# Chunk matrices of two 64-token chunks as quarter-array products, and a reordered router, in a two-layer hybrid trunk

## The diff under test

The masked 128x128 matrices become [128, 64] tiles: partitions 0 to 63 hold one chunk's block, 64 to 127 the other's. Every product of such matrices becomes two matmuls of 64 rows and 64 columns, on the array's first and last quarter; masks, copies and adds work on half as many columns. Products that end in other partitions (W^T, the outputs) are made for one half of the rows, then, behind a wait for their end, for the other (`row_half`). GLA's pairs fit one bank for a head group, so their two parts become one. In the router the 8 router columns are held stationary and the tokens streamed, and the logits turned back by two small transposes; the norm is summed as in the other layers (ones held, 256 columns streamed, the sum in every partition), its scale turned to a column by two one-row matmuls; the queues, the first turned tokens and the softmax's exponential change places.

```diff
+            def row_half(ins):
+                halves[0] += 1
+                ins.then_inc(S("row_half_done"), 1)
+                pe.wait_ge(S("row_half_done"), halves[0])
...
             def pairwise (one of four):
-                        a = lhs[g * HD:(g + 1) * HD, p, t * P:(t + 1) * P]
-                        b = rhs[g * HD:(g + 1) * HD, p, t * P:(t + 1) * P]
-                        last = mm(bank[2 + g][:, m * P:(m + 1) * P], a, b, start=True, stop=True)
+                        for q in range(2):
+                            a, b = (x[g * HD:(g + 1) * HD, p, t * P + q * CH:t * P + (q + 1) * CH] for x in (lhs, rhs))
+                            last = mm(bank[2 + g][rows_of[q], m * CH:(m + 1) * CH], a, b, start=True, stop=True)
...
             def invert_product (the updates and the solve alike):
-                        last = mm(bank[2 + g][:, m * P:(m + 1) * P], ML[:, g, m, :], X[:, g, m, :], start=True,
-                                  stop=True)
+                        for r in rows_of:
+                            last = mm(bank[2 + g][r, m * CH:(m + 1) * CH], ML[r, g, m, :], X[r, g, m, :], start=True,
+                                      stop=True)
...
             def rwkv_solve_nv (W^T; the outputs of RWKV and GLA alike):
-                for g in range(2):
-                    for m, (t, p) in enumerate(hm):
-                        c = p * P + g * HD
-                        last = mm(bank[5][g * HD:(g + 1) * HD, p * T + t * P:p * T + (t + 1) * P],
-                                  tokm[:, 0, t, c:c + HD], Y[:, g, m, :], start=True, stop=True)
+                for q, r in enumerate(rows_of):
+                    for g in range(2):
+                        for m, (t, p) in enumerate(hm):
+                            c = p * P + g * HD
+                            at = p * T + t * P + q * CH
+                            last = mm(bank[5][g * HD:(g + 1) * HD, at:at + CH], tokm[r, 0, t, c:c + HD], Y[r, g, m, :],
+                                      start=True, stop=True)
+                    if q == 0:
+                        row_half(last)
...
             def route():
-                    for t in range(NT):
-                        last = mm(bank[4 + t][:, 0:NE], hT[:, k, t * P:(t + 1) * P], rts[:, k, :], start=(k == 0),
-                                  stop=(k == KB - 1))
+                    last = mm(bank[4][0:NE, 0:T], rts[:, k, :], hT[:, k, :], start=(k == 0), stop=(k == KB - 1))
                 last.then_inc(S("logits_done"), 1)
-                for t in range(NT):
-                    for k in range(KB):
-                        if t == 0 and k % 2 == 0:
-                            pe.wait_ge(S("sq_ready"), 12 + k // 2 + 1)
-                        last = mm(bank[2][:, t:t + 1], uT[:, k, t * P:(t + 1) * P], ones[:, 0:1], start=(k == 0),
-                                  stop=(k == KB - 1))
+                for k in range(KB):
+                    if k % 2 == 0:
+                        pe.wait_ge(S("sq_ready"), 12 + k // 2 + 1)
+                    if k == 4:
+                        pe.wait_ge(S("logits_taken"), 1)
+                        for t in range(NT):
+                            last = nc.tensor.transpose(bank[5][:, t * NE:(t + 1) * NE], lgT[:, t * P:(t + 1) * P],
+                                                       ident[0:NE, 0:NE])
+                        last.then_inc(S("logits_done"), 1)
+                    last = mm(norm_bank(3)[:, 0:T], ones, uT[:, k, :], start=(k == 0), stop=(k == KB - 1))
                 last.then_inc(S("norm_summed"), 1)
...
                 (behind the five queue sums)
+                turn_rows(0)
+                pe.wait_ge(S("row_scaled"), 1)
+                for t in range(NT):
+                    last = mm(norm_bank(3)[:, T + t:T + t + 1], rstd[0:1, t * P:(t + 1) * P], ones[0:1, 0:1],
+                              start=True, stop=True)
+                last.then_inc(S("row_turned"), 1)
+                turn_rows(1)
```

More of the change, by code:

```diff
@@ L103 @@
 CCOL, _at = {}, 0
-for _n, _w in (("ident", 128), ("ones", 128), ("strict", 128), ("incl", 128), ("lev", 6 * 128), ("rot", 128),
+for _n, _w in (("ident", 128), ("ones", 128), ("strict", CH), ("incl", CH), ("lev", 6 * CH), ("eye", CH), ("rot", 128),
                ("blk", 128), ("lnw", 384), ("reset", 768), ("freq", 1), ("tri8", 64), ("before", 128),
@@ L119, in constants @@
     j, i = np.arange(P)[:, None], np.arange(P)[None, :]
-    same = j // CH == i // CH
     put("ident", j == i)
     put("ones", np.ones((P, P)))
-    put("strict", (j < i) & same)
-    put("incl", (j <= i) & same)
-    put("lev", np.concatenate([(j >> (n + 1) == i >> (n + 1)) & ((j >> n) % 2 == 0) & ((i >> n) % 2 == 1)
+    cj, ci = j % CH, np.arange(CH)[None, :]
+    put("strict", cj < ci)
+    put("incl", cj <= ci)
+    put("lev", np.concatenate([(cj >> (n + 1) == ci >> (n + 1)) & ((cj >> n) % 2 == 0) & ((ci >> n) % 2 == 1)
                                for n in range(6)], axis=1))
+    put("eye", cj == ci)
     dj, di = j % HD, i % HD
@@ L221, in build_trunk @@
         tmpA, tmpB, tmpC = (tmps[:, i, :, :] for i in range(3))
-        MT, X, ML, Y, T1 = (mats[:, i, :].rearrange("p (a b c) -> p a b c", a=2, b=4) for i in range(5))
+        MT, X, ML, Y, T1 = (mats[:, i, 0:512].rearrange("p (a b c) -> p a b c", a=2, b=4) for i in range(5))
+        rows_of = [slice(q * CH, (q + 1) * CH) for q in range(2)]
         st = sb("st", [P, RP, P])
@@ L280, in build_trunk @@
         hg = nc.alloc_sbuf_tensor_at("hg", [P, KB, T], F32, offset=address["aqk"])
+        lgT, rcol = sttmp[0:NE, :, :].rearrange("p a c -> p (a c)"), negb
         UTOK_BANKS = (0, 1, 6, 7)
@@ L426, in _ @@
                             pool.wait_ge(S("t1_done"), l * 10 + (lev - 2) * 2 + g + 1)
-                        for m in range(4):
-                            last = nc.gpsimd.tensor_tensor(ML[:, g, m, :], MT[:, g, m, :], C("lev", P, lev * P),
-                                                           ALU.mult)
+                        last = nc.gpsimd.tensor_tensor(ML[:, g, :, :], MT[:, g, :, :], C("lev", CH, lev * CH)
+                                                       .unsqueeze(1).to_broadcast([P, 4, CH]), ALU.mult)
                         last.then_inc(S("level_part"), 1)
@@ L435, in _, with norm @@
             mm = nc.tensor.matmul
-            def norm(n, squares=None):
+            def norm(n):
                 for k in range(KB):
                     if k % 2 == 0:
-                        pe.wait_ge(S("sq_ready"), 4 * (n if squares is None else squares) + k // 2 + 1)
+                        pe.wait_ge(S("sq_ready"), 4 * n + k // 2 + 1)
                     last = mm(norm_bank(n)[:, 0:T], ones, uT[:, k, :], start=(k == 0), stop=(k == KB - 1))
                 last.then_inc(S("norm_summed"), 1)
+            halves = [0]
+            def row_half(ins):
+                halves[0] += 1
+                ins.then_inc(S("row_half_done"), 1)
+                pe.wait_ge(S("row_half_done"), halves[0])
             def project(l, u):
@@ L540, in level0 @@
                     for m in range(4):
-                        last = nc.tensor.transpose(bank[4 + g][:, m * P:(m + 1) * P], T1[:, g, m, :], ident)
+                        for r in rows_of:
+                            last = mm(bank[4 + g][r, m * CH:(m + 1) * CH], T1[r, g, m, :], C("eye", CH)[r, :],
+                                      start=True, stop=True)
                     last.then_inc(S("m0_done"), 1)
@@ L564, in invert_update @@
                         for m in range(4):
-                            last = mm(bank[4 + g][:, m * P:(m + 1) * P], Y[:, g, m, :], T1[:, g, m, :], start=True,
-                                      stop=True)
+                            for r in rows_of:
+                                last = mm(bank[4 + g][r, m * CH:(m + 1) * CH], Y[r, g, m, :], T1[r, g, m, :],
+                                          start=True, stop=True)
                         last.then_inc(S("xd_done"), 1)
                     for m in range(4):
-                        last = mm(bank[2 + g][:, m * P:(m + 1) * P], T1[:, g, m, :], Y[:, g, m, :], start=True,
-                                  stop=True)
+                        for r in rows_of:
+                            last = mm(bank[2 + g][r, m * CH:(m + 1) * CH], T1[r, g, m, :], Y[r, g, m, :], start=True,
+                                      stop=True)
                     last.then_inc(S("yd_done"), 1)
@@ L594, in rwkv_solve_c @@
                         c = p * P + g * HD
-                        last = mm(bank[4][:, t * T + c:t * T + c + HD], Y[:, g, m, :], nv[:, t, c:c + HD],
-                                  start=True, stop=True)
+                        for r in rows_of:
+                            last = mm(bank[4][r, t * T + c:t * T + c + HD], Y[r, g, m, :], nv[r, t, c:c + HD],
+                                      start=True, stop=True)
                 last.then_inc(S("c_done"), 1)
@@ L622, in rwkv_scan @@
```

(117 more changed lines are left out.)

40 lines of the change are left out of this document (18 added, 22 removed).

## What the kernel has to compute

```python
def step(state, inp):                      # RWKV-7, token by token
    r_t, w_t, k_t, v_t, a_t, b_t = inp
    sa = jnp.einsum('bhvk,bhk->bhv', state, a_t)
    state = (state * w_t[:, :, None, :] + sa[..., None] * b_t[:, :, None, :]
             + v_t[..., None] * k_t[:, :, None, :])
    return state, jnp.einsum('bhvk,bhk->bhv', state, r_t)
...
causal = jnp.tril(jnp.ones((C, C), dtype=bool))                  # GLA, C = 64
att = jnp.where(causal, jnp.einsum('bnihk,bnjhk->bnhij', q_in, k_in), 0.0)
o_intra = jnp.einsum('bnhij,bnjhv->bnihv', att, v)
...
u = rms_norm(h, ffn_norm_g[layer])                               # router of layer 1
logits = jnp.einsum('bsd,de->bse', u, w_router)
top_val, top_idx = lax.top_k(logits, TOP_K)
gates = jax.nn.softmax(top_val, axis=-1)
```

## Baseline

| | |
|---|---|
| median of 3 runs | 1716.43 us (1713.92 to 1716.71) |
| profiled execution: time, span | 1716.49 us, 1714.7 us |
| TensorE (PE) busy, share of span | 1652.6 us, 96% |
| VectorE (DVE), ScalarE (ACT), GpSimd (POOL) busy | 1258.6, 1007.9, 42.7 us |
| chain that ended last, by engine | PE 94%, DVE 4%, ACT 1% |
| mean granted TensorE clock, share of full | 0.982 |
| 601 to 622 us (inversion, layer 1): PE, DVE, ACT busy | 21.00, 12.78, 2.79 us |
| 622 to 643 us (solve, start of scan): PE, DVE, ACT busy | 19.56, 9.36, 8.62 us |
| 686 to 730 us (router, first expert tiles): PE busy, clock | 42.86 us, 0.84 |
| one DVE add or mask, one ACT copy of a 128x512 chunk tile | 0.69, 0.60 us |

### Its profile

One profiled execution on the slowest core, in us unless ns is written; L12 is line 12 of the kernel. 1 busy time (PEld: TensorE's weight loads), 2 busy tenths in 40 slices (PEclk: granted clock), 3 DMA queues, 4 the chain that ended last, 5 costly groups with the idle time before them and its releaser, 6 DMA issues.

```text
span 1714.7 us, 29381 instructions
## 1 busy us (share of the span) xinstructions
PE 1652.6 (96%) x11822; PEld 1489.8 (87%) x11822; DVE 1258.6 (73%) x1793; ACT 1007.9 (59%) x1584; POOL 42.7 (2%) x85
## 2 busy tenths in 40 slices
PE   5999979999899999999999999999999999999997
PEld 5888869999887787999999999999999999999996
DVE  5745435555555553798988998988998988988996
ACT  3533233433344321677777777777777777777775
POOL 0004000000000310000000000000000000000000
PEclk8998999999999999899999999999999999999999
DMA  6431033454343102599999999999999999999992
GB/s 234 165 118 38 1 110 116 183 183 182 146 161 111 62 1 86 222 373 361 364 345 333 361 355 365 355 348 342 361 361 370 354 340 350 354 360 358 352 363 103
DMA packets 40959, 430.81 MB, mean 251 GB/s; under 512 B 4944, under 2 KB 5072, under 8 KB 6016
## 3 DMA queue, kind: packets, MB, share of 16 engines
q1 hardware_dynamic: 40784, 428.89, 66.9%
q0 software_dynamic: 48, 0.13, 0.1%
HBM read 427.95 MB, written 1.05 MB: 250 GB/s over the span
## 4 chain that ended last, share of the span: by engine, by line
PE 94%; DVE 4%; ACT 1%; issue 0%; DMA 0%; POOL 0%; SPq 0%; DVEq 0%; ACTq 0%
PE bank L943 37%; PE bank L957 18%; PE bank L829 8%; PE bank L469 7%; PE bank L840 4%; PE bank L765 3%; PE bank L456 2%; PE bank L1012 1%; PE bank L569 1%; PE bank L555 1%; PE bank L565 1%; PE bank L441 1%; PE bank L994 1%; PE bank L923 1%; DVE ring_low L1551 1%; PE bank L659 0%
## 5 line engine op out<-in xcount | busy, mean ns | idle before, releaser
L943 PE MATMUL bank<-w_high,x_low 128*96 128x256 f32 x1792 | 502.1, 280 | 0.0
L943 PE MATMUL bank<-w_high,x_high 128*96 128x256 f32 x1792 | 501.2, 280 | 0.5 <-DVE ring_low L1955 0.5
L1955 DVE TENSOR_TENSOR ring_low<-ring,w_high 128x1024 fp32r<-128x1024 f32 x256 | 301.3, 1218 | 26.1 <-ACT w_high L1407 24.9
L943 PEld LDWEIGHTS bank<-w_high,x_high 128*96 128x96 f32 x1792 | 290.3, 162 | 16.3 <-DVE ring_low L1955 0.6
L943 PEld LDWEIGHTS bank<-w_high,x_low 128*96 128x96 f32 x1792 | 290.1, 162 | 0.0
L943 PE MATMUL bank<-ring_low,x_high 128*96 128x256 f32 x1024 | 287.7, 281 | 0.0
L1407 ACT ACTIVATE w_high<-ring 128x1024 fp32r<-128x1024 f32 x256 | 256.1, 1054 | 0.0
L1955 DVE TENSOR_TENSOR lent_low<-lent,w_high 128x1024 fp32r<-128x1024 f32 x192 | 225.6, 1215 | 9.1 <-ACT w_high L1407 9.1
L943 PE MATMUL bank<-lent_low,x_high 128*96 128x256 f32 x768 | 215.7, 281 | 0.0
L1407 ACT ACTIVATE w_high<-lent 128x1024 fp32r<-128x1024 f32 x192 | 192.4, 1056 | 0.0
L943 PEld LDWEIGHTS bank<-ring_low,x_high 128*96 128x96 f32 x1024 | 165.7, 162 | 8.7
(11 more groups left out here) (321 smaller groups left out, 3035.5 us busy)
## 6 DMA issues: line engine op xcount, KB each, us to landing
ring<-in_moe SPq DMA_DIRECT2D x128, 1536.0 KB, 8.6
lent<-in_moe SPq DMA_DIRECT2D x96, 1536.0 KB, 8.7
ring<-in_ffn SPq DMA_DIRECT2D x22, 1536.0 KB, 6.6
ring<-in_w_in SPq DMA_DIRECT2D x18, 1536.0 KB, 6.3
ring<-in_w_out SPq DMA_DIRECT2D x4, 1536.0 KB, 6.1
ring<-in_w_out SPq DMA_DIRECT2D x2, 1024.0 KB, 4.8
cst<-in_const SPq DMA_DIRECT2D x1, 1360.5 KB, 9.3
ring<-in_w_in SPq DMA_DIRECT2D x2, 576.0 KB, 3.6
```

Source lines behind the costliest of these rows:

```text
L943: last = mm(bank[4 + par][0:CAP, 0:2 * P], x_parts[e // 2 % 2][x][:, 4 * q + k, e % 2, :], w[y], start=(q + k + x + y == 0), stop=(q == 1 ...
L1955: tt(half(low_slot(c % MRING), q), half(slot(c % MRING), q), w_high[:, c % 2, q, :], ALU.subtract).then_inc(S("low_ready"), 1)
```

## Measured

New time over old: 0.9944, so faster.

The changed kernel takes 1705.85 us (median of 7 runs, 1704.74 to 1709.96) beside 1716.71 us for the kernel before (7 runs): a ratio of 0.9944, 95% interval 0.9933 to 0.9955. That is about 10 us faster, on the forecast side and inside the range, but little more than half of the forecast 18 us. The seven executions lie in two groups, four at 1704.7 to 1705.9 us with a mean granted clock of 0.974 and three at 1709.0 to 1710.0 us with 0.970 to 0.971, and the profiled one (1709.96 us, span 1708.2 us) is of the second, so that the trace shows 6.5 of the 10 us.

A forecast was written before the change was run, and what follows sets the result against it. The prediction took TensorE to bound the kernel. From 1716.4 us it subtracted 15 for the chunk products (21 saved, 6 given back) and 3 for the router, giving 1698 us, range 1681 to 1713.

The forecast's parts named there:

- TensorE sets the end, so what leaves it is time gained: Whole kernel: TensorE has 94% of the span, so time leaving it is gained if ACT copies and DVE adds still hide.
- The quarters of a pair overlap in part; a quarter of 85 us is saved: Chunk products, both layers: two 64x64x64 matmuls replace each product, on opposite array quarters, saving 21 of about 85 us.
- the rest at 22: Chunk products besides the inversion's three lines (pairwise, first transpose, GLA pairs, solve): taken as some 22 us.
- A fixed time of about 0.08 us a pass would make it slower: Small matmuls limited by fixed time: doubled instructions add some 25 us, router gives 3 back, 1738 us; chance of slower 0.08.
- Latencies coming out from under shorter products, and half waits, cost 6 us: Chunk stage: fixed latencies of DVE adds and ACT copies uncovered, plus three new half waits per layer, cost 6 us.
- the forecast 0.3: Chunk stage: each of the three new half waits was to cost about 0.3 us per layer.
- The router gives 3 us: Router: faster norm sums and turns, less the turned logits, longer wait for picks and turned scale, net 3 us saved.
- the forecast 3.5: Router norm sums: eight broadcast matmuls of 256 columns were to take about 3.5 us instead of 6.96.
- their single streamed column: Router norm sums before the change: their 6.96 us was put down to streaming one column.
- The expert stage only starts earlier: Experts behind the router: limited by TensorE at 4.5 us a tile, so only their start moves earlier.

## Looking back

### Why the prediction was right in direction and range and twice too large

**The main cause.** The change gains by halving TensorE's time in the chunk products, and gives more than half of that back because TensorE, now faster than what feeds it, stands idle in places and is then granted half clock (1.2 GHz) in the work that follows. Shown: with idle places filled by 4 us a layer of matmuls whose results nobody reads, the changed kernel went from 1705.9 to 1690.7 us (full-array matmuls) and 1686.0 us (matmuls on quarters). Filling only the three waits of 0.8 to 0.9 us ahead of the GLA scans gave 1694.1 us.

**Point by point.**

- *TensorE sets the end, so what leaves it is time gained.* Held for the inversion: from the first pairwise product to the first GLA scan 70.3 us became 49.4 over both layers. It did not hold between the GLA scans: the product there went from 1.9 to 1.0 us, the scans still came every 3.58 us, and what left TensorE became a wait.
- *The quarters of a pair overlap in part; a quarter of 85 us is saved.* Too low. The products that were meant add up to 97 us of busy time in the trace before (63.4 + 33.7, where the prediction put the rest at 22) and to 68 us in the trace after, part of it at half clock. At full clock 16 records of 64x64x64 follow in 0.47 us, 29 ns each, where a 128x128x128 pass took 112 to 120 (16 in 1.8 to 1.9 us): half. The three lines of the inversion took 40.6 instead of 63.4 us with part of both at half clock. In the inversion neighbouring matmuls sit on opposite quarters. Where neighbours sit on the same quarter, as in GLA's output after the change, a record took 53 ns (48 in 2.5 us at full clock), and the 24 passes that they replace, with twice the columns streamed, had taken 2.4 us: nothing was gained there. What decides is the quarter and not the rows alone: the pairwise products, whose neighbours have the same 64 rows and the other 64 columns, follow every 29 ns too (32 records in 0.94 us at full clock). The Trainium skill, TensorE: Matmul & The Clock Gate, Part 3 on packing small matmuls, "The mechanism", says that weight loads overlap with matmuls under way only where the row group differs. The trace agrees for the inversion (29 ns, other rows) and for GLA's output (53 ns, same rows), and not for the pairwise products (29 ns, same rows).
- *A fixed time of about 0.08 us a pass would make it slower* (the strongest other side, 1738 us). Ruled out by the same 29 ns.
- *Latencies coming out from under shorter products, and half waits, cost 6 us.* **This is the step that failed.** The waits came, and longer ones: 2.4 us ahead of the token transposes (0.8 before the change), 0.8 to 0.9 us ahead of the second, third and fourth GLA scan (0.4 at most before), because a loop of 3.58 us through VectorE sets the pace of the scans with or without the change. They only fill time that the products left, and a half wait showed as about 0.2 us in GLA's output, against the forecast 0.3. What was not in the sum is the clock behind them. From the first GLA scan to the second chunk of the RWKV scan the two layers took 74.1 us instead of 63.6, and from there to the norm or router 84.1 instead of 79.8: 14.7 us lost where the sum had 6. With both kinds of gap filled the clock was full as far as the solve: the stretch from the last GLA scan to the solve took 4.2 us instead of 7.4, and the first GLA scan came 2.2 us sooner behind the transposes, in each layer. With only the waits at the scans filled, layer 1 ran at full clock from the scans to the router, and the first of the two stretches took 29.7 us in that layer (35.4 in the changed kernel, 31.8 before), the second 40.1 us (41.7 and 39.6). So without the fall of the clock the first stretch is 2 us shorter than before the change, and in the second only 0.5 us is lost at full clock.
- *The router gives 3 us.* Alone it gives more: with the router part by itself the kernel took 1712.9 us, 5.3 below the kernel before, and the whole stretch ran at full clock, 18.5 instead of 22.3 us. In the changed kernel the clock fell at 687 us and stayed low to 702: 20.3 us, and the experts took 1011.2 instead of 1008.5 us. Norm sums took 4.0 us against the forecast 3.5. The prediction laid the 6.96 us of the norm sums before the change to their single streamed column; the granted clock was 0.50 in all of them, so part of it was the clock's. How they would have run at full clock was not measured.
- *The expert stage only starts earlier.* True of its course; its length changed by 2.7 us with the clock at its start.

**Luck in the number.** The products gained more than forecast, and the clock, which was not in the sum, took more than the sum allowed for; the two misses pull in opposite directions. That 1705.9 us lies inside the range does not show the sum to be right: with the gaps filled the same change took 1686.0 us, 31 us below the kernel before.

**How it adds up.** In the profiled execution: -20.9 (inversion) + 10.5 + 4.2 (scan, projection, norm) - 2.1 (router) + 2.7 (experts) - 0.9 = -6.5 us; the median run gained 10. The parts by themselves gained 10.7 us (chunks) and 5.3 us (router).

**What stays open.** In the changed kernel the clock fell at the gather of the tokens. With the router part alone it did not, and neither did it with both parts and the waits at the GLA scans filled (18.5 us for the router, clock 1.00), so the router's new order is not enough to bring it about; what is was not settled. It makes some 4 us between the traces. What sets the length of a fall is open too: behind the same GLA scans of layer 0 the clock was back at full by 184 us with the chunk part alone and at half until about 190 in the changed kernel, and the stretch from the first GLA scan to the second chunk of the RWKV scan took 33.8 us in the one and 38.7 in the other. The 6 us by which the parts are more than the whole are therefore not attributed. A version with the outputs' neighbours on different quarters wasn't tried.

### What to carry to other kernels

Where a change takes time from the busiest engine in a stage that a loop through other engines paces, write down the waits that it uncovers and look at the granted clock behind them, not only at their length: here three waits of 0.8 to 0.9 us were followed by some 10 us at half clock in one layer and some 20 us in the other. Splitting a block-diagonal product into quarters halves its time only where neighbours in program order sit on different quarters of the array. And before a gain is given up as lost, fill the gaps with matmuls that nobody reads: it is a short experiment and here it was also the better kernel.

### What the hardware showed that was not expected

- More work made the kernel faster: about 4 us of unread matmuls a layer took 15 us (full array) to 20 us (quarters) off.
- Three rounds of the scan with waits of 0.76, 0.76 and 0.93 us were followed by some 10 us at half clock in layer 1; with these waits filled the clock stayed full there. With them filled in layer 0, but the longer wait ahead of the transposes left open, it still fell later, from about 174 us. Behind a wait of 2.4 us, with three of 0.8 to 1.6 us in the 14 us ahead of it, it fell as well, and with the 2.4 us alone filled it did not.
- Matmuls of 64 rows, 64 columns and 64 streamed held the clock as well as full ones: 1.00 in the filled stretches with either.
- 64x64x64 float32 matmuls follow every 29 ns a pass where neighbours sit on different quarters, with other rows or with the same rows and other columns, and every 53 ns on the same quarter.
